# Weight loads of the first tiles by whole megabytes, preceding tokens behind the first branch-A weights, key norm and exponential placed later

## The diff under test

The query weights 2 and 3 and the value-gate weights come as pairs of 1 MB with one semaphore each, where each block of 512 KB had its own. The constants, two loads before, are one load behind the query weights. The preceding tokens are loaded behind the first branch-A weights, where they were ahead of them, and TensorE sums their squares one tile later. The scaling of the query gain on VectorE stands later. The key norm moves behind the last split. In the gated branches the exponential, the normalisation of the probabilities and their transposes each move by one tile.

```diff
-                if stage == "k":
+                if stage == "q":
+                    dst, src = slot.rearrange("p (b n) -> p b n", b=2), w_kq[3:5].rearrange("b p n -> p b n")
+                elif stage == "k":
...
             def load_q(j, done):
-                at = j % 2 * BLOCK
-                sp.dma_start(ring[:, j // 2, at:at + BLOCK], w_kq[1 + j]).then_inc(done, 16)
-
-            def load_u(j, done):
-                at = j % 2 * BLOCK
-                sp.dma_start(ring[:, 2 + j // 2, at:at + BLOCK], w_u[j]).then_inc(done, 16)
+                sp.dma_start(ring[:, 0, j * BLOCK:(j + 1) * BLOCK], w_kq[1 + j]).then_inc(done, 16)
 
             sp.dma_start(xo_gains[:, :], x_own).then_inc(x_in, 16)
-            load_q(0, first_in[0])
+            load_q(0, first_in)
             load_q(1, unit_in[0])
-            sp.dma_start(const_sb[:, 0:C_HEADS], const[:, 0:C_HEADS]).then_inc(const_in, 16)
-            load_q(2, first_in[1])
-            load_q(3, unit_in[1])
-            load_u(0, first_in[2])
-            load_u(1, unit_in[2])
-            sp.dma_start(const_sb[:, C_HEADS:C_CONVF], const[:, C_HEADS:C_CONVF]).then_inc(heads_in, 16)
-            load_u(2, first_in[3])
-            load_u(3, unit_in[3])
+            load(1)
+            sp.dma_start(const_sb[:, 0:C_CONVF], const[:, 0:C_CONVF]).then_inc(const_in, 16)
+            for n in range(2, 5):
+                load(n)
             sp.dma_start(xp[:, :, :], x_prev).then_inc(xp_in, 16)
-            for n in range(4, len(STREAM)):
+            for n in range(5, len(STREAM)):
                 load(n)
@@ ScalarE
                 sigmoid(Z_GA, i, 0)
-                if i == 5:
+                if i == 6:
...
                     act.activation(probs[:, :], probs[:, :], ACT.Exp).then_inc(exps, 1)
...
                 sigmoid(Z_GC, i, KD)
-                if i == 2:
+                if i == 3:
                     act.wait_ge(probs_turned, 1)
@@ VectorE
-            dve.wait_ge(const_in, 16)
-            dve.tensor_scalar(q_scale[:, :], col(C_QG), HD ** -0.5, None, ALU.mult).then_inc(dve_step, 1)
-            n.up()
             dve.wait_ge(x_rooted, 1)
...
             dve.wait_ge(made, 4)
+            dve.wait_ge(const_in, 16)
+            dve.tensor_scalar(q_scale[:, :], col(C_QG), HD ** -0.5, None, ALU.mult).then_inc(dve_step, 1)
+            n.up()
...
             branch_a(3)
-            norm_k()
             for i in range(2, SVV_PIECES):
                 split_piece(i)
+            norm_k()
...
-                if i == 6:
+                if i == 7:
                     scale_probs()
@@ TensorE
                 if z == Z_Q:
-                    pe.wait_ge(first_in[0], 16)
-                elif z == Z_Q + 2:
-                    pe.wait_ge(first_in[1], 16)
-                elif z in (Z_U, Z_U + 2):
-                    pe.wait_ge(first_in[2 + (z - Z_U) // 2], 16)
+                    pe.wait_ge(first_in, 16)
                 else:
                     pe.wait_ge(*loaded(n))
...
                 from_h(z + 1, WA)
+                from_h(z + 2)
                 if j == 0:
...
                     sums(bank(5, TP), ones[:, :], xp_sq[:, 0, :]).then_inc(x_summed, 1)
-                from_h(z + 2)
...
                 product(Z_GC + 2 * i + 1, y_c, tiles=KB, ready=lambda k: (y_c_ready, k + 1))
-                if i == 1:
+                if i == 2:
                     turn_probs()
```

More of the change, by code:

```diff
@@ L233, in hybrid_layer @@
         alibi_in = sem("alibi_in")
-        first_in = [sem(f"first_in{n}") for n in range(4)]
+        first_in = sem("first_in")
         xp_in = sem("xp_in")
-        heads_in = sem("heads_in")
         ident_in = sem("ident_in")
@@ L333, in _ @@
         def _(sp):
-            pairs = {"a": w_a, "out": w_out, "up": w_up, "down": w_down}
+            pairs = {"u": w_u, "a": w_a, "out": w_out, "up": w_up, "down": w_down}
             gated = {"gc": w_gc, "ga": w_ga, "gb": w_gb}
@@ L856, in _ @@
                 from_h(Z_U + g)
-            pe.wait_ge(heads_in, 16)
+            pe.wait_ge(const_in, 16)
             pe.wait_ge(q_squared, 4)
```

## The program it belongs to

```python
h = rmsnorm(x, mix_norm_g)
a_b, a_c, a_h, q, k, v, s_u, s_v, gate = split(h @ w_in + b_in)
y_a = a_b * causal_dwconv(a_c * a_h, conv_a_w)               # branch A
y_b = sliding_window_attention(q, k, v, q_gain, k_gain, sink) # q, k normed per head
y_c = spatial_gating(gelu(s_u), gelu(s_v), sgu_norm_g, sgu_w, sgu_b)
merged = sum_i sigmoid(gate_i) * (y_i @ w_branch_i)
x = x + merged @ w_out
up = causal_dwconv(rmsnorm(x, ffn_norm_g) @ w_up, conv_f_w)
out = x + (silu(up_g) * up_v) @ w_down
```

## Where the time went without the edit

| | |
|---|---|
| time of the profiled execution | 268.62 us |
| its span, from the first to the last instruction | 266.7 us (cores 264.5 to 266.7) |
| TensorE busy | 258.2 us (97%) |
| VectorE busy | 157.6 us (59%) |
| ScalarE busy | 80.4 us (30%) |
| DMA over the span | 74.97 MB, mean 281 GB/s |
| granted TensorE clock | 0.999 to 1.000 on every core |
| other timed runs | 268.82 and 291.15 us |

### One profiled run, no edit

One profiled execution on the slowest core, in us unless ns is written; L12 is line 12 of the kernel. 1 busy time (PEld: TensorE's weight loads), 2 busy tenths in 40 slices (PEclk: granted clock), 3 DMA queues, 4 the chain that ended last, 5 costly groups with the idle time before them and its releaser, 6 DMA issues.

```text
span 266.7 us, 5195 instructions; the slowest of 8 cores (264.5 to 266.7 us)
## 1 busy us (share of the span) xinstructions
PE 258.2 (97%) x2090; PEld 249.2 (93%) x2090; DVE 157.6 (59%) x410; ACT 80.4 (30%) x141; POOL 6.5 (2%) x22
## 2 busy tenths in 40 slices
PE   8798999999999999999999999999999999999995
PEld 8697999989999999999999999999999999999993
DVE  0540599691434561332223358888888898898782
ACT  1464231640610712111111182334133223403400
POOL 0000000000300000000001200000000000000000
PEclk9999999999999999999999999999999999999999
DMA  5999999999999998888999999999999999992002
GB/s 137 311 292 339 314 332 334 264 305 339 335 320 282 278 287 264 243 253 276 314 336 338 324 340 291 331 317 331 312 331 343 331 320 343 306 342 112 0 2 79
DMA packets 18631, 74.97 MB, mean 281 GB/s; under 512 B 1584, under 2 KB 1840, under 8 KB 18608
## 3 DMA queue, kind: packets, MB, share of 16 engines
q1 hardware_dynamic: 18608, 74.64, 87.3%
HBM read 74.11 MB, written 0.52 MB: 280 GB/s over the span
## 4 chain that ended last, share of the span: by engine, by line
PE 85%; DMA 7%; DVE 3%; SPq 3%; issue 1%; ACT 0%
PE psum L831 67%; PE psum L994 12%; DMA ring<-in_w_a 7%; PE psum L888 3%; DVE split_lo L559 1%; SPq L367 1%; SPq L363 1%; DVE scratch L599 1%; PE psum L903 0%; PE psum L939 0%; PE psum L951 0%; ACT split_hi L492 0%; SPq L372 0%; PE psum L917 0%; PE psum L843 0%
## 5 line engine op out<-in xcount | busy, mean ns | idle before, releaser
L831 PEld LDWEIGHTS psum<-scratch,ring 128*128 128x128 f32 x704 | 81.7, 190 | 1.6
L831 PE MATMUL psum<-scratch,ring 128*128 128x130 f32 x704 | 82.0, 274 | 0.0
L831 PE MATMUL psum<-h,ring 128*128 128x130 f32 (+2 forms) x656 | 80.0, 278 | 2.0 <-DMA ring<-in_w_a 1.8
L831 PEld LDWEIGHTS psum<-h,ring 128*128 128x128 f32 x656 | 76.9, 191 | 3.2 <-DMA ring<-in_w_a 2.2
L565 DVE TENSOR_TENSOR split_lo<-ring,split_hi 128x2048 fp32r<-128x2048 f32 x11 | 25.1, 2284 | 0.0
L444 ACT ACTIVATE scratch<-psum,const_sb 128x130 f32<-128x130 f32 (+1 forms) x25 | 9.2, 373 | 51.0 <-PE psum L831 50.9
L748 DVE TENSOR_TENSOR scratch<-psum,scratch 128x130 f32<-128x130 f32 x16 | 4.7, 293 | 30.8 <-PE psum L831 30.3
L542 ACT ACTIVATE parts_hi<-scratch 128x128 fp32r<-128x128 f32 x22 | 6.8, 310 | 51.4 <-DVE scratch L803 51.4
L438 ACT ACTIVATE split_hi<-ring 128x2048 fp32r<-128x2048 f32 x11 | 20.9, 1896 | 0.0
L994 PE MATMUL psum<-split_hi,parts_hi 128*128 128x512 f32 x44 | 19.0, 432 | 0.0
L994 PE MATMUL psum<-split_lo,parts_hi 128*128 128x512 f32 x44 | 17.5, 397 | 0.0
(11 more groups left out here) (134 smaller groups left out, 271.7 us busy)
## 6 DMA issues: line engine op xcount, KB each, us to landing
ring<-in_w_up SPq DMA_DIRECT2D x22, 1024.0 KB, 11.2
ring<-in_w_down SPq DMA_DIRECT2D x11, 1024.0 KB, 11.5
ring<-in_w_a SPq DMA_DIRECT2D x6, 1024.0 KB, 21.1
ring<-in_w_ga SPq DMA_DIRECT2D x8, 768.0 KB, 19.8
ring<-in_w_gc SPq DMA_DIRECT2D x8, 768.0 KB, 7.1
ring<-in_w_gb SPq DMA_DIRECT2D x8, 768.0 KB, 5.2
ring<-in_w_out SPq DMA_DIRECT2D x4, 1024.0 KB, 9.6
ring<-in_w_kq SPq DMA_DIRECT2D x5, 512.0 KB, 10.1
```

The costliest lines, as they stand in the source:

```text
L831: mm = pe.matmul(bank(z % 4, width), ring[:, n % RING, at + k * P:at + (k + 1) * P], moving[:, k, first:first + width], start=k == 0, stop ...
```

## On the chip

Run time stayed within half a per cent, down by 0.22%.

| | before | after |
|---|---|---|
| median of all executions | 268.20 us (42 executions) | 267.51 us (43 executions) |
| ratio, 95% interval | | 0.9978 [0.9969, 0.9987] |
| profiled execution, its span | 268.62, 266.7 us | 267.85, 265.9 us |
| TensorE busy | 258.2 us | 257.9 us |

The kernel is faster by 0.6 us (0.3 to 0.8 us by the interval), far within 2%. The ratio compares undisturbed executions only, while the medians are of all of them. The slowest core is core 7 before and core 2 after.

A forecast was written before the change was run, and what follows sets the result against it. TensorE was taken to bound the kernel, busy 258.2 of 266.7 us, with about 4 us to gain at most. Net +0.1 us, less up to 0.4 us for the split, from 268.6 us: 268.4 us, range 267.2 to 270.0.

The forecast's parts named there:

- +0.1 us for the loads: Start of the kernel up to branch A: the new load order only moves the wait forward, net +0.1 us.
- up to -0.4 us for the split: Split stage: the key norm, now behind the splits, may remove TensorE's 0.4 us wait for a split.
- The wait for weights only moves forward: Ahead of branch A: new waits for pairs replace the branch-A wait; branch A starts at about 27.3 against 27.24 us.
- waits of 1.5 and 0.2 us: Query tiles wait 1.5 us for blocks 2 and 3; constants and two value-gate blocks cost another 0.2 us.
- query block 1, put at 11.8 us: Query tiles: block 1 lands near 11.8 us and TensorE is through with it at 13.7 us.
- The wait of 1.8 us for branch-A weights: Start of branch A: its weights land about 1.6 us sooner, near 25.6 us, so this wait goes.
- the 4 us that could be had at most: Whole span: TensorE's named waits of 1.8, 1.8, 1.0 and 0.4 us limit the gain to about 4 us.
- The next megabyte is there when it is needed: Branch A: the megabyte after its first weights lands at about 30.6 us, in time for TensorE.
- The key norm, placed behind the splits: VectorE at the split stage: moving it may remove the 0.4 us wait for a split.
- The exponential moves among places where TensorE shows no wait: Gated branches: exponential, transposes and normalisation move where TensorE shows no wait; no term in the sum.
- The strongest way to a slower kernel: Start: new waits of 1.5 and 1.7 us add up while the branch-A wait stays, giving 271.8 us, within 2%.

## Afterwards

### Why the prediction was right in its time, and where its steps missed

The forecast was no change beyond 2%: 268.4 us, range 267.2 to 270.0, against 268.6 us before. Measured were 267.51 us, ratio 0.9978 [0.9969, 0.9987]. The main cause of the 0.6 us is work moved off TensorE's path in two places: the key norm behind the splits (split stage 14.02 instead of 14.68 us, on every core) and the exponential behind one more sigmoid (26.69 instead of 27.20 us to the first `y_c` product). Over all eight cores the first, alone, shortened the mean span by 0.76 us and the second by 0.52, and the new loads with the later sum lengthened it by 0.28. Alone, the first gave a ratio of 0.9959 [0.9946, 0.9972] and the second 0.9971 [0.9959, 0.9984]; the new order of loads with both put back gave 1.0006 [0.9989, 1.0024].

The forecast of -0.2 us was put together from +0.1 us for the loads and up to -0.4 us for the split. That the time lay in the range is owed in part to its width of 2.8 us: the larger half of the gain was not in the sum.

1. *The wait for weights only moves forward, so the loads change the time by +0.1 us.* Right in outcome, with +0.28 us in the mean span of the cores. Forecast were waits of 1.5 and 0.2 us for the query and value-gate pairs and branch A at 27.3 us. On the slowest core after, they were 1.25, 0.46 and 1.08 us and branch A began at 27.15 us (27.24 on the slowest core before; at the mean of the cores 25.64 against 25.67). The second value-gate pair's wait of 1.08 us was not in the sum, and query block 1, put at 11.8 us there, was multiplied from 10.17 us on.
2. *The wait of 1.8 us for branch-A weights was counted in full among the 4 us that could be had at most.* Wrong in its reason. The wait lay beside a chain over ScalarE and VectorE (root of the head sums, squares of the preceding tokens, their sum, norm, first eviction): from the head sums to the split stage it took 28.01 or 28.02 us on seven cores before, though branch A began 1.4 to 2.2 us behind the head sums. Only on the slowest core, where the 1.8 us were read, did it take 28.49 us, so about 0.5 us of that wait was on the path. In a kernel with the paired loads, but with the preceding tokens loaded and summed where they were before, the wait for weights was gone and one of 1.25 us for that sum stood in its place, at a ratio of 1.0050 [1.0034, 1.0066]. With the tokens behind and their sum one tile later as well, as in the changed kernel, the stretch is 27.08 us on six of eight cores, which gives back most of the later start (head sums at 24.75 instead of 23.67 us at the mean). The wait was not always free: with the exponential group alone moved, one core stood 1.90 us there, its granted clock fell to 0.50, and it lost 2.3 us.
3. *The next megabyte is there when it is needed.* Right where TensorE comes late (one core of the changed kernel waited 0.5 us), not where it comes early: with single loads, the tokens behind the first branch-A weights and the sum later, seven of eight cores waited 0.3 to 1.1 us for the second megabyte.
4. *The key norm, placed behind the splits, may give up to 0.4 us, the wait that the profile shows.* Right mechanism, term too small: 0.66 us. Records of pipelined matmuls overlap, and the idle column undercounts a stop by the overlap and the slower restart.
5. *The exponential moves among places where TensorE shows no wait.* This step failed: 0.51 us. The wait was in the trace as 0.27 us of "issue", with no engine named, and was a PSUM bank not yet read by a sigmoid that stood behind the exponential.
6. *The strongest way to a slower kernel, 271.8 us by adding waits*, did not come; the nearest kernel, with the paired loads but the old place of the tokens and their sum, took 268.84 us.

The Trainium skill ("Perfetto Trace Analysis", DMA Optimizations) says that smaller DMAs may let some work start sooner. The runs agree at the start (query head sums begin at 22.9 to 23.7 us at the mean of the cores with loads of 512 KB, at 24.2 to 24.8 with pairs of 1 MB) and show why it was worth little here: the tiles that began sooner waited for later weights, since the queue moved 298 GB/s either way (5 to 25 us, mean of the cores before and after).

### What to carry to other kernels

Before counting a wait for a load as gain, look at what runs beside it: measure from a fixed mark ahead of it to a mark behind it on all cores, and where that stretch is the same while the load lands at different times, another chain sets it. Read stops of TensorE from the steps between start times, not from the idle column, and look into "issue" gaps by asking which bank or buffer the next instruction needs. In an engine's fixed order, put what waits for others (here an exponential with two table loads) behind the small reads that free TensorE's banks.

### What the runs showed of the hardware

- A stop of TensorE that the profile gives as 0.40 us cost 0.66 us in its stage, and one of 0.27 us cost 0.51 us, equal on every core. After a stop the first step was 0.25 us instead of 0.15.
- Stretches in which TensorE waits for no load repeat to 0.04 us over cores and executions (14.02 and 14.68, 26.69 and 27.20 us), while the start of the same code differed by 0.8 us in the mean of the cores. Effects of 0.2% are read more safely from such stretches, or from the mean span of the cores, than from totals.
- Waits of 0.5 to 1.8 us on TensorE left the granted clock at 1.00 in every window of 5 us of the first 70 us, before and after. A wait of 1.90 us in one other run was followed by a fall to 0.50 (1.2 GHz) from about 25 to 28.5 us, and the stretch grew from 28.01 to 30.28 us.
- Loading 1 MB at once instead of twice 512 KB made the queue no faster: 312 against 311 GB/s from 10 to 15 us, and 298 GB/s in both from 5 to 25 us.
